# A decoder block on eight cores: MLP rows turned by DMA, retention keys turned by TensorE, one sequence for the window heads' normalisation, and two squares moved

**Trace summary.** How to read it: one execution, slowest core, us unless ns; L and a number is a source line. 1 busy time by engine, 2 the same in 40 slices (tenths; PEclk the granted TensorE clock), 3 DMA queues, 4 the chain that set the end, 5 groups by cost and what they waited for, 6 DMA issues and landing times.

```text
span 2140.5 us, 50451 instructions; the slowest of 8 cores (2130.3 to 2140.5 us)
## 1 busy us (share of the span) xinstructions
PE 2068.8 (97%) x17456; PEld 1476.5 (69%) x17456; DVE 857.8 (40%) x1640; ACT 751.5 (35%) x1900; POOL 757.7 (35%) x1200
## 2 busy tenths in 40 slices
PE   6979999999999899999999999999999999999998
PEld 3437777777777687787788766666666666666664
DVE  4856777877777333333333311111111111111110
ACT  4525555555554222222222322233323333222221
POOL 4202333333233222223222444444444444444432
PEclk9989999999999999999999999999999999999999
DMA  9944655555554867767875631111011111110000
GB/s 169 185 85 107 134 128 127 130 121 140 121 126 108 171 126 151 163 137 146 168 144 136 198 128 40 41 40 36 35 41 41 40 40 41 40 40 21 21 21 21
DMA packets 209718, 209.14 MB, mean 98 GB/s; under 512 B 145984, under 2 KB 154944, under 8 KB 208448
## 3 DMA queue, kind: packets, MB, share of 16 engines
q1 hardware_dynamic: 184768, 164.49, 27.3%
q0 software_dynamic: 24128, 40.38, 14.0%
q10 hardware_dynamic: 576, 1.05, 0.2%
HBM read 157.89 MB, written 62.91 MB: 103 GB/s over the span
## 4 chain that ended last, share of the span: by engine, by line
PE 77%; DVE 7%; issue 5%; DMA 5%; POOL 4%; ACT 1%; SPq 1%; DVEq 0%; POOLq 0%; ACTq 0%
PE bank L1468 21%; PE bank L561 17%; PE bank L1451 15%; PE bank L569 9%; PE bank L1192 5%; PE bank L575 4%; POOL uT L1567 3%; DVE ret L932 2%; DMA xb<-xprev 2%; PE bank L672 2%; DVE PTs L915 1%; PE bank L372 1%; DMA xin<-xprev 1%; DMA wo<-w_out 1%; PE bank L362 1%
## 5 line engine op out<-in xcount | busy, mean ns | idle before, releaser
L1451 PE MATMUL bank<-cxT,wup 128*128 128x256 bf16 x4096 | 458.8, 273 | 6.4 <-ACT rr L1491 6.4
L1468 PE MATMUL bank<-wdn,uT 128*128 128x512 bf16 x2048 | 444.6, 379 | 0.0
L1451 PEld LDWEIGHTS bank<-cxT,wup 128*128 128x128 bf16 x4096 | 398.8, 98 | 60.2 <-issue 10.9
L1567 POOL TENSOR_TENSOR uT<-rr 128x256 bf16<-128x256 f32 x512 | 350.0, 692 | 103.2 <-ACT rr L1491 98.8
L1468 PEld LDWEIGHTS bank<-wdn,uT 128*128 128x128 bf16 x2048 | 200.3, 98 | 238.3
L1491 ACT ACTIVATE rr<-bank 128x256 f32<-128x256 f32 x512 | 196.1, 383 | 268.8 <-PE bank L1451 197.9
L1522 DVE SCALAR_TENSOR_TENSOR ctmp<-bank,dss,gpml 128x512 f32<-128x512 f32 x64 | 45.1, 746 | 540.8 <-POOL dss L1556 540.8
L575 PE MATMUL bank<-winA,xT 128*128 128x512 bf16 (+1 forms) x1288 | 251.4, 346 | 0.0
L561 PE MATMUL bank<-xTg,wg 128*128 128x256 bf16 x2048 | 236.3, 274 | 4.5 <-ACT sgr L1227 4.5
L561 PEld LDWEIGHTS bank<-xTg,wg 128*128 128x128 bf16 x2048 | 201.5, 98 | 31.8 <-issue 4.6
L569 PE MATMUL bank<-xT,winA 128*128 128x128 bf16 x3336 | 201.8, 219 | 0.0
(11 more groups left out here) (114 smaller groups left out, 2353.9 us busy)
## 6 DMA issues: line engine op xcount, KB each, us to landing
xin<-x SPq DMA_DIRECT2D x32, 512.0 KB, 5.1
xres<-x SPq DMA_DIRECT2D x32, 512.0 KB, 6.2
out<-xres SPq DMA_DIRECT2D x32, 512.0 KB, 4.0
cx<-out SPq DMA_DIRECT2D x16, 1024.0 KB, 5.1
out<-cx SPq DMA_DIRECT2D x32, 512.0 KB, 2.6
xb<-xprev POOLq DMA_DIRECT2D x16, 512.0 KB, 16.6
xT_s<-xT SPq DMA_DIRECT2D x32, 256.0 KB, 2.2
ret_s<-ret SPq DMA_DIRECT2D x32, 256.0 KB, 4.8
```

Of the source, the lines that this page charges most:

```text
L1451: ins = pe.matmul(bank[n % 3][:, 0:256], lhsT=wup[:, k, ft * 128:(ft + 1) * 128], rhs=cxT[g % 2][:, k, :], start=(k == 0), stop=(k == 7))
L1468: ins = pe.matmul(bank[4 + 2 * cc + ct][:], lhsT=uT[:, ff, cc * 128:(cc + 1) * 128], rhs=wdn[:, ff, ct * 512:(ct + 1) * 512], start=(ff == ...
L1567: pool.tensor_tensor(out=uT[:, ft, :], in0=rr[n % 2][:], in1=rr[n % 2][:], op=ALU.mult).then_inc(po_u, 1)
```

**Old kernel.**

| what | before |
|---|---|
| median of 3 runs | 2136.74 us (2136.26 to 2137.74) |
| profiled execution, time / span of slowest core | 2142.08 us / 2140.5 us |
| TensorE matmul busy, whole span | 2068.8 us (97%) |
| 0 to 55 us: TensorE / VectorE busy, DMA share | 36.74 / 26.13 us, 0.97 |
| 55 to 207 us | 136.58 / 102.33 us, 0.64 |
| 224 to 760 us (first stage) | 515.12 / 394.42 us, 0.57 |
| 760 to 1220 us (second) | 459.28 / 159.53 us, 0.71 |
| 1220 to 2140.5 us (MLP) | 904.34 / 162.25 us, 0.12 |
| TensorE waits for `swa` (VectorE), 0 to 300 us / 230 to 740 us | 1.6 us in 7 / 9.0 us in 29 |

**Reference program.**

```python
h = rmsnorm(x, pre_mix_norm)
q_r, k_r, v_r, g_r, q_s, k_s, v_s, gate_r, gate_s = jnp.split(h @ w_in, SPLIT_IDX, axis=-1)
# retention, per chunk of 128 rows
o_inner = einsum('bnhij,bnjhe->bnihe', (q k^T) * decay, v)
kv      = einsum('bnjhd,bnjhe->nbhde', k * exp(log_gamma * (C - 1 - pos)), v)   # keys with decay
s       = chunk_decay * s + kv
ret = silu(g_r) * groupnorm(o_inner + q_dec @ s_prev)
swa = softmax_with_sink(q_s, k_s) @ v_s                # window 128, 8 heads in 2 key groups
x += rmsnorm((sigmoid(gate_r) * (ret @ w_ret_out) + sigmoid(gate_s) * (swa @ w_swa_out)) @ w_out)
x += rmsnorm(square(relu(rmsnorm(x) @ w_up)) @ w_down)
```

**Modification.** Four edits. In the MLP, rows of group 1 and later go from `cxs` to `cxT` by a transposing DMA on SyncE's queue, in place of eight TensorE transposes, a PSUM bank and a VectorE copy. `win_norm` handles both head groups in one sequence with one reciprocal of eight values, and the window scores of group g wait for that group's result alone. In the opening stage the first two squares of the kernel's own rows are placed at tiles 29 and 30. The retention keys are turned by four TensorE transposes into bank 5 and multiplied with the decay by VectorE from there; the DMA, `krow` and GpSimd's product are gone.

```diff
@@ act_prefix
-            if i == 26 or i == 27:
-                act_squares(act, i - 27)
+            if i == 29 or i == 30:
+                act_squares(act, i - 30)
@@ ret_scores(c)
             ins.then_inc(pe_rs, 1)
+            if c >= 1:
+                pe.wait_ge(ve_ret, 4 * c)
+            else:
+                pe.wait_ge(ve_S0, 4)
+            for h in range(4):
+                ins = pe.transpose(out=bankh[5][:, h * 128:(h + 1) * 128], in_=krT[c % 2][:, h, :], identity=ident[:])
+            ins.then_inc(pe_kt, 1)
@@ win_scores(c, blk)
-                if c >= 1:
-                    pe.wait_ge(ve_sw, 2 * c)
-                else:
+                if c == 0:
...
             else:
                 pe.wait_ge(ve_pt, c + 1)
-                if c >= 1:
-                    pe.wait_ge(ve_ret, 4 * c)
-                else:
-                    pe.wait_ge(ve_S0, 4)
+                pe.wait_ge(ve_kd, c + 1)
             for g, q_, k_ in ((0, qA, kA), (1, qB, kB)):
+                if blk == 1 and c >= 1:
+                    pe.wait_ge(ve_sw, 2 * c + g - 1)
@@ kv(c)
-            pe.wait_ge(po_kd, c + 1)
+            pe.wait_ge(ve_kd, c + 1)
@@ VectorE, decays(c), after the product of the scores
+            dve.wait_ge(pe_kt, c + 1)
+            if c >= 2:
+                dve.wait_ge(pe_kv, 2 * (c - 1))
+            dve.tensor_tensor(out=kdec[c % 2][:], in0=bankh[5][:, 0:512].rearrange("p (h d) -> p h d", h=4),
+                              in1=c_kd[:].unsqueeze(2).to_broadcast([128, 4, 128]), op=ALU.mult).then_inc(ve_kd, 1)
@@ win_norm(c)
             for g in range(2):
                 dve.wait_ge(pe_pv, 2 * c + g + 1)
...
+                dve.tensor_tensor(out=d8[:, g * 4:(g + 1) * 4], in0=out[g][:, :, 64],
+                                  in1=es[c % 2][:, 8 + g * 4:8 + (g + 1) * 4], op=ALU.add).then_inc(ve_den, 1)
+            dve.wait_ge(ve_den, 2 * c + 2)
+            dve.reciprocal(out=r8, in_=d8).then_inc(ve_rec, 1)
+            dve.wait_ge(ve_rec, c + 1)
+            for g in range(2):
                 dve.tensor_tensor(out=swa[c % 2][:, g * 256:(g + 1) * 256].rearrange("p (r d) -> p r d", d=64),
...
@@ pe_third
-            up(g, 0, 20)
-            if g + 1 < NG:
-                pe_prep(pe, 2 * g + 2)
-            up(g, 20, 25)
-            if g + 1 < NG:
-                pe_prep(pe, 2 * g + 3)
-            up(g, 25, 32)
+            up(g, 0, 32)
             down(g)
@@ dve_third
-                dve_prepT(dve, 2 * g + 2)
-                dve_prepT(dve, 2 * g + 3)
@@ sp_third, ahead of the stores of group g: rows(2 * g + 2), rows(2 * g + 3)
+        def rows(c):
+            g, cc = divmod(c, 2)
+            sp.wait_ge(ve_cxs, c + 1)
+            if g >= 2:
+                sp.wait_ge(pe_up, 32 * (g - 1))
+            if c >= 3:
+                wait_cxT(sp, c - 1)
+            sp.dma_start_transpose(out=cxT[g % 2][:, :, cc * 128:(cc + 1) * 128], in_=cxs[c % 2][:]
+                                   ).then_inc(ld_cxT[g % 2], 16)
```

More of the change, by code:

```diff
@@ L212, in build @@
     PTs = sb([128, 2, 8, 128], BF16, "PTs")
-    krow = sb.ring(2, [128, 4, 128], BF16, "krow")
     kdec = sb.ring(2, [128, 4, 128], BF16, "kdec")
@@ L289, in build @@
         sem(n) for n in ("ac_qr", "ve_kr", "ac_qs", "ve_ks", "ve_vs", "ac_v", "ac_th", "ve_sg")]
-    pe_rs, ve_pt, po_kd = sem("pe_rs"), sem("ve_pt"), sem("po_kd")
-    ld_krow = [sem("ld_krow%d" % i) for i in range(2)]
+    pe_rs, pe_kt, ve_pt, ve_kd = sem("pe_rs"), sem("pe_kt"), sem("ve_pt"), sem("ve_kd")
     pe_ms, ve_mr, ve_mx, ac_ex, po_es, ac_es = [
@@ L315, in build @@
     ld_cx = [sem("ld_cx%d" % i) for i in range(4)]
+    ld_cxT = [sem("ld_cxT%d" % i) for i in range(2)]
     st_out = [sem("st_out%d" % i) for i in range(4)]
@@ L329, in after_first, with wait_cxT @@
         e.wait_ge(po_sb, NT)
+    def wait_cxT(e, c):
+        g, cc = divmod(c, 2)
+        e.wait_ge(ld_cxT[g % 2], 32 * ((g + 1) // 2) - 16 + 16 * cc)
     def after_first_stores(e):
@@ L868, in kr @@
             if c >= 2:
-                dve.wait_ge(pe_rs, c - 1)
-                dve.wait_ge(ld_krow[c % 2], 16 * (c // 2))
+                dve.wait_ge(pe_kt, c - 1)
             dve.tensor_copy(out=krT[c % 2][:].rearrange("p h t -> p (h t)"), in_=bank[1][:]).then_inc(ve_kr, 1)
@@ L941, in win_norm @@
                 dve.wait_ge(ve_sw, 2 * (c - 1))
+            out = [bank[6 + g][:, 0:264].rearrange("p (r d) -> p r d", d=66) for g in range(2)]
+            d8 = den[c % 2][:, 0:8]
+            r8 = den[c % 2][:, 8:16]
             for g in range(2):
                 dve.wait_ge(pe_pv, 2 * c + g + 1)
[L944 to L951, removed]
+                dve.tensor_tensor(out=d8[:, g * 4:(g + 1) * 4], in0=out[g][:, :, 64],
[4 more added lines that the diff above has]
+            for g in range(2):
                 dve.tensor_tensor(out=swa[c % 2][:, g * 256:(g + 1) * 256].rearrange("p (r d) -> p r d", d=64),
-                                  in0=o[:, :, 0:64], in1=r4.unsqueeze(2).to_broadcast([128, 4, 64]), op=ALU.mult
+                                  in0=out[g][:, :, 0:64],
+                                  in1=r8[:, g * 4:(g + 1) * 4].unsqueeze(2).to_broadcast([128, 4, 64]), op=ALU.mult
                                   ).then_inc(ve_sw, 1)
@@ L1013, in state_copy @@
             pool.tensor_copy(out=Sbf[c % 2][:], in_=S[:]).then_inc(po_sb, 1)
[L1015 to L1021, removed]
         def sink_shift(c):
@@ L1056, in pool_first @@
         pool_root(pool, 2)
-        pool.wait_ge(ld_c1, 16 * 19)
         for c in range(NT):
-            decays(c)
             sink_shift(c)
@@ L1083, in sp_turn @@
         sp.dma_start_transpose(out=xT[c % 3][:], in_=xs[c % 2][:]).then_inc(ld_xT[c % 3], 16)
[L1085 to L1091, removed]
     def sp_group(sp, g):
@@ L1111, in sp_first @@
             sp.dma_start(out=xT_d[c], in_=xT[c][:].rearrange("p k t -> p (k t)")).then_inc(st_xT[c], 16)
-        sp_keys(sp, 0)
         for c in range(NT):
@@ L1126, in sp_first @@
                 sp_turn(sp, c + 2)
-            if c + 1 < NT:
-                sp_keys(sp, c + 1)
             if c == NT - 2:
@@ L1154, in pe_prep @@
         pe.wait_ge(ve_cxs, c + 1)
[L1155 to L1159, removed]
+        pe.wait_ge(ve_btmp, 2 * (NT - 3) + 2)
+        pe_transposes(pe, bankh[6 + c], cxs[c], pe_ctr)
     def pe_second(pe):
@@ L1213, in act_row_squares @@
             if c >= 2:
-                act.wait_ge(pe_ctr, c - 1)
+                if c < 4:
+                    act.wait_ge(pe_ctr, c - 1)
+                else:
+                    wait_cxT(act, c - 2)
                 act.wait_ge(ve_cxs, c - 1)
@@ L1254, in dve_prep @@
         dve.wait_ge(po_crs, c + 1)
-        if c >= 2:
+        if 2 <= c < 4:
             dve.wait_ge(pe_ctr, c - 1)
+        elif c >= 4:
+            wait_cxT(dve, c - 2)
         dve.scalar_tensor_tensor(out=cxs[c % 2][:], in0=cx[c // 2 % 4][:, c % 2, :], scalar=css[c % 4][:, 2:3], in1=gpl[:],
@@ L1260, in dve_prepT @@
     def dve_prepT(dve, c):
-        g, cc = divmod(c, 2)
         dve.wait_ge(pe_ctr, c + 1)
[L1263 to L1266, removed]
+        dve.tensor_copy(out=cxT[0][:, :, c * 128:(c + 1) * 128],
+                        in_=bankh[6 + c][:, 0:1024].rearrange("p (k t) -> p k t", k=8)).then_inc(ve_cxT, 1)
     def dve_second(dve):
@@ L1442, in up @@
         def up(g, f0, f1):
-            pe.wait_ge(ve_cxT, 2 * g + 2)
+            if g == 0:
+                pe.wait_ge(ve_cxT, 2)
+            else:
+                wait_cxT(pe, 2 * g + 1)
             for ft in range(f0, f1):
@@ L1583, in sp_third @@
                 sp_pair(sp, g + 3)
+            if g + 1 < NG:
+                rows(2 * g + 2)
+                rows(2 * g + 3)
             for cc in range(2):
```

**Effect.** New time over old: 0.9913, so faster.

The changed kernel takes 2116.94 us (median; before beside it 2138.20 us). The ratio, taken from means, is 0.9913, 95% interval 0.9883 to 0.9942: about 19 us faster, between 12 and 25. In two of the eight runs behind that ratio, the profiled one (2132.39 us) among them, cores of the first die were granted a lower clock for part of the time, so that I read the stages from cores 4 to 7; the other six runs took 2112.78 to 2118.10 us, median 2113.9, 24 us less than before.

The account below looks back on a forecast made before the run. The prediction took TensorE to bound every stage but the opening. Its terms, -13.5 (MLP), -3 (first stage) and -8.5 us (opening), summed to -25 us, giving 2112 us, range 2103 to 2121 us.

Parts of the forecast that it names:

- MLP, forecast -13.5: MLP stage: thirty sets of eight transposes, 0.45 us each, leave TensorE's line; the replacing DMA gives nothing back.
- First stage, forecast -3: First stage: normalisation waits of 10.6 us go, four key transposes a chunk add 7.1 us; net about -3 us.
- VectorE's added product: First stage: 0.68 us more on VectorE fits its 1.30 us idle; if VectorE paces chunks instead, 2144 us.
- Opening, forecast -8.5: Opening: ScalarE's row-load wait falls to some 5 us; -8.5 us counted, not the whole 16.
- VectorE's wait for the last block of value weights: Opening, tile 28: if these weights land near 130 us, TensorE stops about 5 us; if early, 2106 us.
- The sum, -25 us: Whole kernel: -13.5 (MLP), -3 (first stage) and -8.5 (opening) make -25 us, 2112 us.

**Why the prediction was right, and which of its terms were off.**

The main cause is shown: 30 sets of eight transposes left TensorE's line in the MLP, where it waited only 6.4 us for anything else, and the stage went from 911.7 to 898.3 us; with that edit alone it took 898.1 us. The second cause is the one-sequence normalisation of the window heads, 13.0 us alone and 7.0 us together with the key transposes.

- **MLP, forecast -13.5, measured -13.4 us.** One set held TensorE for 0.45 us between two neighbouring starts, and that times thirty was the gain. The DMAs that replace the sets landed in 3.2 us (median; longest 9.0) while a group takes about 56 us, so nothing was given back. The Trainium skill, page "VectorE: DVE Perf Modes", section "Rules for kernel authors", advises TensorE for a 128x128 transpose whose result may lie in PSUM and the DMA otherwise; here the measurement decides the other way, because TensorE was the engine that set the time.
- **First stage, forecast -3, measured -7.0 us: right way, one term too small.** The forecast took the waits that the trace lists for the normalisation, 10.6 us, and added 7.1 us for the transposes. The 10.6 came from two overlapping stretches; core 7 lists 9.3 us in 31 waits. And the listed wait is too small, because it counts from the modelled end of the matmul before. Timeline of the kernel before, core 7:

```profile
513.45 0.39 PE L649 MATMUL bank<-qrT,krT 128*128 128x128 bf16 x4
514.42 0.38 PE L672 MATMUL bank<-kA,qA 128*128 128x128 bf16 x4 [0.58 <-DVE swa L952]
```

  The starts lie 0.97 us apart. Four matmuls in a row need 4 x 0.056 = 0.22 us, so TensorE lost 0.75 us where 0.58 is listed. Over all 32 chunks of core 7 the starts lie 0.673 us apart on average before, 14.4 us lost in all; 0.223 us with the normalisation alone, nothing lost; 0.447 us after, where the 7.2 us above four matmuls are the four transposes. So -14.4 + 7.2 = -7.2 us, and the stage measured -7.0. The Trainium skill, page "TensorE: Matmul & The Clock Gate", section "Single matmul latency", gives (398 + N) / 2.4 ns for one matmul, by which 219 ns is the estimate at 128 columns, and its section "Step-by-step: what each phase is for" measured 55.6 ns from start to start in a row; the trace agrees: 219 ns (with the modelled end) are listed for each, and they start 0.056 us apart.
- **The two edits of the first stage do not add.** With only the retention keys turned by TensorE, the transposes ran inside the gap and the stage grew by 2.2 us. Put beside the faster normalisation, which removes that gap, the same edit cost 6.0 us (511.8 to 517.8 us). So the keys' edit took back nearly half of what the normalisation gave; the change without it was not run.
- **VectorE's added product costs next to nothing, as forecast.** Its 0.68 us a chunk would have been 22 us in all; with the keys' edit alone the stage grew by 2.2 us, about what it moves from run to run, and after the whole change the idle time ahead of the masked copy only shrank, from 1.30 to 0.95 us in the chunks shown.
- **Opening, forecast -8.5, measured -5.2 us on the median of cores 4 to 7 and -8.9 on core 7.** The mechanism held: ScalarE's stop for the row load no longer holds TensorE (the forecast left some 5 us of it; core 7 had none, cores 4 and 5 3.3 us), and VectorE's wait for the last block of value weights, issued after the rows, took its place (6.69 us of TensorE on core 7 where 13.74 stood). The size was read from core 7 alone, which had the longest stop; on cores 4 to 6 it had been 7.8 to 10.6 us, so less was to be had there. With the two squares moved alone the opening took 176.3 us, 1.7 us less, within the 2 us by which it moves from run to run; how much of the 5.2 us is theirs is not shown. With the weights and rows loaded ahead of the small constants the second stop went too, and the opening took 163.5 us. Windows of core 7 before, after, and with that order of loads (granted clock behind the five busy times):

```profile
120.00:137.40 17.40, 5.32 (x19) 2.50 (x20) 0.98 (x3) 6.82 (x11) 1.60 (x4) 0.51 0.41 85
```

```profile
130.50:137.40 6.90, 3.12 (x8) 1.17 (x9) 5.79 (x14) 1.15 (x2) 0.00 (x0) 0.51 0.00 0
```

```profile
100.00:160.00 60.00, 59.54 (x435) 34.25 (x434) 44.98 (x95) 28.14 (x43) 4.56 (x10) 1.00 0.54 107
```

  A clock of 0.51 is in the main the lower of TensorE's two levels, 1.2 GHz. TensorE worked at it for some 5.3 us before (from 132.08 us) and 3.1 us after (from 134.28 us), so an estimated 1 us of the gain is the clock; with the other order of loads this stretch had the full clock.
- **The sum, -25 us, was good partly by luck:** the first stage gave 4 us more and the opening about 3 us less. By the stages of cores 4 to 7 the kernel is 25 us shorter. The ratio makes it 19 us; cores 0 and 1, granted 0.81 of the clock through most of the opening of the profiled execution, took 16 us longer there than cores 4 to 7, which the forecast did not foresee.

**What to carry to other kernels.**

Measure what an engine with pipelined work loses by the distance of starts, less what the work between them needs, and not by the listed wait, which leaves out the last instruction's tail (0.17 us a time here, 5 us in all). Before a wait is priced as removed, find the wait that ends next behind it, and read it on several cores, not on the slowest alone. Two edits that use the same idle gap are not to be added: work moved into a gap is free only until another edit closes the gap.

**What was not expected of the hardware.**

After a stop TensorE did not always come back at a lower clock. In the profile after, a stop of 2.44 us on core 3 was followed by eight matmuls in 1.89 us (granted clock 1.00), one of 3.78 us on core 6 by eight in 2.44 us (0.51 from 132.1 us, 1.2 us after the restart), and one of 5.96 us on core 2 by eight in 3.57 us (0.50 from 130.6 us, 0.9 us before the restart). The length of the stop alone does not settle it: with the two squares moved alone, one of 3.91 us on core 6 was followed by eight matmuls in 1.89 us.

Cores 0 and 1 were granted a clock of 0.81 from about 26 to 187 us in the profiled execution after, and their opening took 189 us where the other cores took 168 to 173. Cores 2 and 3 of the same die were granted 0.98 and 0.99 on average from 27 to 185 us, but 0.81 from 2038 to 2100 us, and their MLP took 910 us where the others took 898.3. Nothing in the traces says why; the cause stays open.
